# Value rows of the sample token: summed on VectorE from the landed weight tiles, with one fp32 matmul per head group

### Which function is being tuned?

```python
def split_proj(u, w_in_l):
    n, t, _ = u.shape
    p = u @ w_in_l                                   # u: 1024 features
    o = 3 * DIL_WIDTH
    qkv = p[..., :o].reshape(n, t, 3, N_GROUPS, HEADS_PER_GROUP, HEAD_DIM)
...
        u = rms_norm(x, g_mix[l])
        qkv, z, qm, gates = split_proj(u, w_in[l])
...
                q_g, k_g, v_g = qkv[:, :, 0, g], qkv[:, :, 1, g], qkv[:, :, 2, g]
                o, lse = dilated_sample(q_g, win_caches[g][l], k_g, v_g, biases[g], dil, win)
```

### Which lines change?

The three sample jobs stay in the list, but each is one fp32 matmul. VectorE multiplies each 256-wide piece of a landed fp32 value tile (1024 features in eight pieces over two tiles) by the sample's feature in that partition and adds it to `v_sum`, which has two buffers; the third group waits until the first group's sample job is done. The matmul against `mean` (all entries 1/1024) sums over the partitions, and the taking multiplies by 1024 (`D`), where it multiplied by the token's reciprocal root before, since `u_own` holds that factor already. The sample's own sum-of-squares matmul, its square root and its reciprocal go away.

```diff
-V_FIRST = [KEY0[g] + b * P for g in range(NG) for b in range(KEYS[g] // P)] + [SLOT_S]
+V_FIRST = [KEY0[g] + b * P for g in range(NG) for b in range(KEYS[g] // P)]
...
+        v_sum = sb("v_sum", [P, 2, GW])
...
                 for n, first in enumerate(V_FIRST):
-                    w = P if n < len(V_FIRST) - 1 else 2
-                    last = pe.matmul(ps[0:w, 5, 8 + 2 * n:10 + 2 * n], ssum[:, first:first + w], mean[:, 0:2],
+                    last = pe.matmul(ps[:, 5, 8 + 2 * n:10 + 2 * n], ssum[:, first:first + P], mean[:, 0:2],
                                      start=True, stop=True)
...
-                    pe.wait_ge(sem("v_rooted"), 2)
+                    pe.wait_ge(sem("v_rooted"), 1)
...
                     out = ps[0:n, bank, 0:GW]
+                    if n == 2:
+                        pe.wait_ge(sem("v_summed"), at[0] + 1)
+                        pe.matmul(out, mean[:, 0:2], v_sum[:, at[0] % 2, :], start=True, stop=True).then_inc(job_done, 1)
+                        continue
...
-                    act.activation(v_col[0:2, 20:22], ps[0:2, 5, 28:30], ACT.Sqrt, bias=eps[0:2, :]
-                                   ).then_inc(sem("v_rooted"), 1)
...
+            def sample_v(t):
+
+                g, half = divmod(t - T_V, 2)
+                if half == 0 and g == 2:
+                    dve.wait_ge(job_done, LAST_JOB[T_V] + 1)
+                for k in range(4):
+                    w, column = tile_raw[SLOT[t]][:, k * GW:(k + 1) * GW], u_own[:, 4 * half + k, P:P + 1]
+                    to = v_sum[:, g % 2, :]
+                    if half == 0 and k == 0:
+                        ins = dve.tensor_scalar(to, w, column, None, ALU.mult)
+                    else:
+                        ins = dve.scalar_tensor_tensor(to, w, column, to, ALU.mult, ALU.add)
+                    if half == 1 and k == 3:
+                        ins.then_inc(sem("v_summed"), 1)
+                    else:
+                        order.then_wait(ins)
+
             def split_one(t):
                 dve.wait_ge(w_split_high, split_count(t))
+                if T_V <= t < T_Z:
+                    sample_v(t)
                 low = dve.tensor_tensor(tile_low[SLOT[t]], tile_raw[SLOT[t]], tile_high[SLOT[t]].bitcast(F32), ALU.subtract)
...
-                    dve.wait_ge(sem("v_rooted"), 2)
+                    dve.wait_ge(sem("v_rooted"), 1)
                     dve.reciprocal(v_col[:, 0:20], v_col[:, 0:20])
-                    dve.reciprocal(v_col[0:2, 20:22], v_col[0:2, 20:22])
...
                     if b == KEYS[g] // P:
-                        dve.tensor_scalar(v_new(g), ps[0:1, bank, 0:GW], v_col[0:1, 20:21], None, ALU.mult
+                        dve.tensor_scalar(v_new(g), ps[0:1, bank, 0:GW], float(D), None, ALU.mult
                                           ).then_inc(job_taken, 1)
```

### What did one profiled run look like?

One profiled execution on the slowest core, in us unless ns is written; L12 is line 12 of the kernel. 1 busy time (PEld: TensorE's weight loads), 2 busy tenths in 40 slices (PEclk: granted clock), 3 DMA queues, 4 the chain that ended last, 5 costly groups with the idle time before them and its releaser, 6 DMA issues.

```text
span 910.0 us, 14220 instructions; the slowest of 8 cores (902.1 to 910.6 us)
## 1 busy us (share of the span) xinstructions
PE 871.6 (96%) x6240; PEld 714.9 (79%) x6240; DVE 437.4 (48%) x692; ACT 220.5 (24%) x319; POOL 74.2 (8%) x104
## 2 busy tenths in 40 slices
PE   4799999999999998999999959989999999999996
PEld 3577777777777776777777748878798899999996
DVE  6665354444444446666777994654433324111112
ACT  5431112121212122333344452021111120300010
POOL 1600000000000000000020030015143100000000
PEclk9899999999999999999999978999989999999999
DMA  8122222212222221222232242367956679999980
GB/s 237 47 71 70 69 73 70 70 70 70 71 70 70 70 74 65 70 72 76 67 128 77 70 145 100 111 201 237 273 146 216 229 234 305 281 319 309 293 253 24
DMA packets 52589, 125.12 MB, mean 137 GB/s; under 512 B 4331, under 2 KB 25979, under 8 KB 52239
## 3 DMA queue, kind: packets, MB, share of 16 engines
q1 hardware_dynamic: 49584, 113.03, 39.4%
q0 software_dynamic: 2944, 11.19, 4.0%
HBM read 119.29 MB, written 4.91 MB: 136 GB/s over the span
## 4 chain that ended last, share of the span: by engine, by line
PE 88%; DVE 6%; DMA 2%; POOL 2%; ACT 1%; issue 1%; SPq 1%; DVEq 0%; POOLq 0%
PE ps L550 19%; PE ps L553 17%; PE ps L554 17%; PE ps L810 15%; PE ps L838 4%; PE ps L785 2%; PE ps L824 2%; PE ps L787 2%; PE ps L788 2%; POOL ssum L1419 2%; PE ps L829 2%; DMA x_full<-in_x 1%; PE ps L645 1%; DVE w_low_half L1081 1%; PE ps L665 1%; DVE u_half L1091 1%
## 5 line engine op out<-in xcount | busy, mean ns | idle before, releaser
L553 PE MATMUL ps<-u_half,w_low_half 128*128 128x352 bf16 (+3 forms) x1120 | 337.6, 314 | 0.0
L554 PE MATMUL ps<-u_half,w_low_half 128*128 128x352 bf16 (+3 forms) x1120 | 335.9, 313 | 0.0
L550 PE MATMUL ps<-u,w_high 128*128 128x352 f32 (+3 forms) x1120 | 223.3, 341 | 14.8 <-DVE w_low_half L1083 12.0
L550 PEld LDWEIGHTS ps<-u,w_high 128*128 128x128 f32 x1120 | 183.4, 190 | 26.5 <-issue 16.1
L553 PEld LDWEIGHTS ps<-u_half,w_low_half 128*128 128x128 bf16 x1120 | 109.6, 98 | 68.6 <-issue 0.9
L554 PEld LDWEIGHTS ps<-u_half,w_low_half 128*128 128x128 bf16 x1120 | 110.2, 98 | 50.1
L1081 DVE TENSOR_TENSOR w_low_half<-w_low_full,w_high 128x1024 bf16<-128x1024 f32 x86 | 108.3, 1260 | 62.7 <-ACT w_high L884 62.6
L884 ACT ACTIVATE w_high<-w_low_full 128x1024 fp32r<-128x1024 f32 x86 | 90.1, 1053 | 139.6 <-DMA w_low_full<-in_w_stream 139.2
L919 ACT ACTIVATE act_tmp<-act_tmp 128x704 f32<-128x704 f32 x22 | 17.4, 791 | 222.7 <-DVE act_tmp L1131 222.7
L810 PE MATMUL ps<-u_own,w_low_full 128*128 128x130 f32 x576 | 69.7, 278 | 0.0
L810 PEld LDWEIGHTS ps<-u_own,w_low_full 128*128 128x128 f32 x576 | 67.0, 192 | 2.3 <-issue 2.2
(11 more groups left out here) (250 smaller groups left out, 858.2 us busy)
## 6 DMA issues: line engine op xcount, KB each, us to landing
w_low_full<-in_w_stream SPq DMA_DIRECT2D x138, 512.0 KB, 3.9
hid_full<-in_w_stream SPq DMA_DIRECT2D x35, 512.0 KB, 5.9
u_full<-in_w_stream SPq DMA_DIRECT2D x19, 512.0 KB, 6.5
x_full<-in_w_stream SPq DMA_DIRECT2D x17, 512.0 KB, 5.0
x_full<-in_x SPq DMA_DIRECT2D x8, 352.0 KB, 11.1
out_k<-hid_full POOLq DMA_DIRECT2D x1, 1284.0 KB, 12.0
hid_full<-in_mem POOLq DMA_DIRECT2D x1, 1024.0 KB, 5.0
x_full<-bias_rows POOLq DMA_DIRECT2D x4, 256.0 KB, 5.6
```

What stands on the lines that cost most here:

```text
L550: pe.matmul(out, w[0], act[:, k, 0, cols], start=first, stop=False)
L553: pe.matmul(out, w[1], act16[:, k, 1, cols], start=False, stop=False)
L554: return pe.matmul(out, w[2], act16[:, k, 0, cols], start=False, stop=last)
```

### How fast was the old version?

| | |
|---|---|
| Time, median of 3 runs | 911.47 us (909.69 to 912.61) |
| Profiled execution | 912.52 us |
| Span of its slowest core (core 7) | 910.6 us |
| Spans of the eight cores | 902.1 to 910.6 us |
| Granted TensorE clock, mean of each core | 0.977 to 0.986 |
| TensorE matmuls busy | 871.6 us, 96% |
| VectorE busy | 437.4 us, 48% |
| ScalarE busy | 220.5 us, 24% |
| GpSimd busy | 74.2 us, 8% |
| Chain that ended last | PE 88%, DVE 6%, DMA 2% |

### Faster or slower?

The kernel now needs 0.68% more time.

The changed kernel takes 917.24 us (median of 6 runs), the kernel before 910.64 us (6 runs). The ratio is 1.0068, with a 95% interval of 1.0046 to 1.0090, which is 6.2 us. The kernel is slower, where 909.7 us and a range of 906.5 to 914.0 were predicted. TensorE is busy for 868.4 us instead of 871.6 us; VectorE for 448.6 instead of 437.4.

The account below looks back on a forecast made before the run. TensorE was taken to bound the stage: -6.9 us of its work, +3.2 and +1.4 us of waits on VectorE gave -2.3 us; with half a microsecond off for later tile loads, 909.7 us was forecast, range 906.5 to 914.0.

Parts of the forecast that it names:

- prediction of a small gain: Whole kernel: 909.7 us; chances: faster by over 0.3% 0.30, within 0.3% 0.50, slower by over 0.3% 0.20.
- the sum: Stage of the value jobs: -6.9 on TensorE, +3.2 and +1.4 for waits on VectorE, together -2.3 us.
- TensorE was to be spared three jobs of 2.76 us: TensorE, value stage: 8.3 us removed, three fp32 matmuls of 256 columns added at 1.4 us, worth -6.9 us.
- The first value job was to start 3.2 us later: Ahead of the first value job: products of two tiles, 1.6 us each, stand before the splits TensorE awaits, +3.2 us.
- The estimate: VectorE: each 256-wide product takes 0.4 us, four per tile 1.6 us.
- The taking of value job 1: Behind the fifth tile's sums: 4.2 us from group 0's sample job, against one TensorE job of 2.76 us, +1.4 us.
- The other tiles have slack: Value stage: tiles other than the first two and the fifth were given no added cost.
- for tile loads that start later: Behind the value stage: half a microsecond taken off the gain for later tile loads.
- most of the gain was to reach the end: Behind the value stage: TensorE stays the limit, so most of the -2.3 us should reach the kernel's end.
- The way to a slower kernel: Value stage: products of 0.7 us, stalls +5.6 and +2.6, second half-clock job +2.7; +4.0, about 915.5 us; slower by over 0.3%: 0.20.

### Why the prediction of a small gain was wrong

The main cause of the slowdown is the place of the 24 products: they stand on VectorE ahead of the splits that TensorE waits for, so that the work spared on TensorE is given back in waits. With the products moved behind the takings of the value jobs, the ratio to the kernel before falls from 1.0068 to 0.9976, 8.4 us. A second effect was not in the sum at all: the weight loads at the end of the stage run into the stores of keys and values, the one for the first memory-query job arrives too late on some cores, and the slowest of eight cores sets the time. With these 3.6 MB of stores left out, the changed kernel's ratio falls from 1.0068 to 1.0014, 4.9 us. With both it is 0.9944, 5.1 us faster than before.

Point by point:

- TensorE was to be spared three jobs of 2.76 us and to get three matmuls of 0.47 us each. Held: each took 0.54 us, a saving of 6.7 us instead of 6.9.
- The first value job was to start 3.2 us later, for eight products of 0.4 us. Right in kind, too small: the accumulating product took 0.49 us and 0.52 from start to start, and the idle time ahead of the first job rose from a median of 3.1 to 7.2 us, +4.0 in the mean. The estimate lay between a quarter of a 1024-wide subtract (0.31 us) and a 256-wide scaling (0.48 us); the product took what the scaling takes. The Trainium skill, page "VectorE: DVE Perf Modes", section "The TRN2 errata — SBUF-src ops pay a fixed extra latency per instruction", says that short operations each pay a fixed latency and gives (N+151)/0.96 ns for an fp32 addition of N columns; this trace agrees for the 1024-wide subtract (1.22 us both), while the 256-wide products, a multiply and an add in one instruction, took 0.49 us where the formula gives an estimate of 0.42.
- The taking of value job 1, which stands behind the fifth tile's products, was to cost 1.4 us. Held: 1.55 us on all eight cores.
- "The other tiles have slack", a term put at nothing. This step failed. The sixth value tile's slot is released by group 0's sample job. Before, TensorE had four jobs, 11 us, from then until it needed the tile. Now it has 8.7 us of work and the 1.6 us wait, while load, rounding, products and split took 12.6 us on the slowest core. TensorE stood still for 2.0 us there and 0.4 to 2.2 us on the other cores, and on four of the eight the next job ran at 1.2 GHz (4.59 us on the slowest core, where a full-clock one takes 2.7). With the products moved away the wait stayed, 0.6 to 2.7 us: it comes from the shorter TensorE work, not from VectorE alone. Before the change the value stage took 37.7 us in the mean of the cores, and -6.7 + 1.55 would have left 32.6; this wait (1.5 us in the mean) and the slow job (0.8) bring it to 34.9, and 35.1 were measured.
- Half a microsecond was taken off "for tile loads that start later", and most of the gain was to reach the end. This step failed, and it is the one that moved the slowest core. GpSimd's bias work begins when the first value job is done, and its stores follow; the first memory-query job's weights are loaded when the last value job is done. Counted from GpSimd's first load behind the first value job, the weight load came 2.5 us sooner, since the stage is shorter, and the stores 2.5 us later (medians of the cores), and the distance between them fell from 9.1-11.5 to 2.5-6.6 us. The late start of the first value job is not what brings them together: with the products moved behind the takings that job starts as before, and the load came closer still, from 0.4 us behind the first store to 2.4 us ahead of it. Why the stores came later was not tried; GpSimd's first wait for its bias loads was 5.5 to 7.5 us instead of 4.3 to 6.2, and on three cores its second round of additions took 4.3 to 5.8 us instead of 3.3. The load took 12.5 to 22.4 us instead of 7.9 to 10.7, against 17.7 us of room. The stage between grew by 0.4 to 4.8 us on five of eight cores: on the slowest, 2.2 us of waiting for that load and 1.1 us for a z tile, loaded at the same time, that was split late. With the stores cut, neither wait was left on any core of the profiled execution. The Trainium skill, page "DMA: Bandwidth & Descriptors", section "Queues, rings and completion order", says that each DMA engine takes turns between the queues that have work; the traces agree in so far as the same load took 5.0 to 6.9 us on all cores of the changed kernel when the other queue's stores were cut.
- The way to a slower kernel was put at +4.0 us, by products of 0.7 us and a second job at half clock behind the new idle time. The second half-clock job came, on four of eight cores and behind the sixth tile's wait; the products were 0.52 us apart. What it lacked is the late load.

By means over the cores of the profiled executions the stages add up to +4.0 (idle) - 2.6 (value stage) + 1.6 (z stage) = +3.0 us. The whole executions bear this out: the mean over the eight cores is 909.0 us in five executions of the changed kernel, 3.5 us above the 905.5 us in 20 of the kernel before, and the slowest core is up by 6.2. With the stores cut the mean is 906.0 and the slowest core is up by 1.3 us (its interval, 0.9998 to 1.0030, includes no change). So the late load costs the mean 3.0 us and the slowest core 4.9, since it falls on some cores only: three of eight waited for it in the profiled execution. With the products left out the mean fell to 901.4 us, while the slowest core, with this load as late as 25.5 us, gained little or nothing. Why one core's load takes 12.5 us and another's 22.4 at similar distances is open: no run kept the cores apart.

### What carries over to other kernels?

Work moved from a busy engine to an idle one counts with its place in that engine's order: here the same 24 products made the kernel 8.4 us longer ahead of the splits than behind the takings. When a stage is shortened, list every load whose slot is released at its start or whose issue is tied to its end, and compare the load's time with what is left of the work: 8.7 us of matmuls no longer covered 11.4 us of load, rounding and split. And look for other queues' transfers that are tied to another event, so that a shorter stage moves the load towards them: with eight cores, a load that is late on one of them is enough.

### What did the runs show of the hardware that was not expected?

- A 512 KB load that landed in 5.0 to 6.9 us in the changed kernel with the stores cut took up to 26.12 us when 3.6 MB of stores were issued around it by another queue. Which came first mattered in the run with the products moved: 5.7 to 8.4 us on the seven cores where the load was issued 1.8 to 2.4 us ahead of the first store, 26.12 us where it was issued 0.4 us behind. With the products left out it took 4.8 to 23.0 us where it was issued 0.4 to 1.5 us ahead of the first store, so order alone does not tell.
- The granted clock fell to 1.2 GHz for the job behind an idle time of 2.7 to 3.8 us on every core of the kernel before, and in the changed kernel also for the one behind 1.9 to 2.2 us. In the other runs an idle time of 1.9 us was followed by such a job on one core and by a full-clock one on another, and idle times of 2.4 to 2.6 us on some cores by a full-clock one: the length alone does not decide. The first value job took 5.49 us after 3.8 us of idleness and 4.55 us after 7.2 us, so the longer wait was not followed by a longer slow stretch.
- Three VectorE instructions that began while GpSimd was adding took longer than elsewhere. The subtract of the split, 1.22 us elsewhere, took 2.13 us on the slowest core with the products moved, and GpSimd's additions ended 1.05 us after its start; in the kernel before one took 1.74 us, 0.6 us of it beside them; after the change a product took 1.35 us instead of 0.49, 1.06 us of it beside them. No run left GpSimd's work out, so it is not shown that this is the cause of the 0.5 to 0.9 us that each took longer.
